# The low-rank gate of a gated linear attention layer in four tiles of the TensorE array, one token quarter per tile

**Trace summary.** The page is one execution under the profiler, slowest core; times in us unless marked ns, Lnnn a source line. Parts: engine busy times, 40 slices in busy tenths (PEclk is TensorE's granted clock), DMA queues, the critical chain, the costliest instruction groups (busy, mean ns, idle before and its releaser), DMA issues.

```text
span 2245.2 us, 35796 instructions; the slowest of 8 cores (2208.8 to 2245.2 us)
## 1 busy us (share of the span) xinstructions
PE 2077.9 (93%) x13449; PEld 1257.7 (56%) x13449; DVE 875.2 (39%) x1348; ACT 498.5 (22%) x914; POOL 289.0 (13%) x318
## 2 busy tenths in 40 slices
PE   6989979998699999976888999999999999999997
PEld 2554434443256444545765666666666666666666
DVE  5153453255567332334543123333333333333336
ACT  3222211224223100454551120101010101011114
POOL 0000001000004010024555520000000000000000
PEclk9999989999799999988998999999999999999999
DMA  9977739637435976524415664424343434343403
GB/s 235 216 187 218 199 85 155 113 51 182 123 72 92 152 120 141 119 65 155 137 65 108 165 105 95 90 61 89 63 85 66 85 67 80 71 80 71 76 20 153
DMA packets 103242, 253.36 MB, mean 113 GB/s; under 512 B 42273, under 2 KB 50353, under 8 KB 95122
## 3 DMA queue, kind: packets, MB, share of 16 engines
q0 software_dynamic: 29040, 136.39, 35.5%
q1 hardware_dynamic: 73746, 114.62, 16.4%
q10 hardware_dynamic: 288, 0.05, 0.0%
HBM read 348.78 MB, written 38.63 MB: 173 GB/s over the span
## 4 chain that ended last, share of the span: by engine, by line
PE 76%; DMA 9%; DVE 5%; issue 4%; ACT 2%; SPq 2%; POOL 1%; DVEq 0%; ACTq 0%; POOLq 0%
PE ps L994 20%; PE ps L1018 20%; PE ps L614 13%; PE ps L622 9%; PE ps L961 4%; DMA xc_n<-xT 3%; PE ps L904 2%; DMA Kt_u<-ck 2%; DMA xs_x<-xo 2%; PE ps L750 1%; PE ps L834 1%; PE ps L726 1%; DMA vscr<-vt_p 1%; DMA xres_o<-xo 1%; POOL ptl_a L1341 1%
## 5 line engine op out<-in xcount | busy, mean ns | idle before, releaser
L1018 PE MATMUL ps<-HT_m,wd_m 128*128 128x348 bf16 (+3 forms) x3072 | 453.7, 310 | 0.3 <-ACT HT_m L1286 0.3
L994 PE MATMUL ps<-A_n,wu_m 128*128 128x348 bf16 (+1 forms) x3072 | 452.7, 310 | 0.0
L994 PEld LDWEIGHTS ps<-A_n,wu_m 128*128 128x128 bf16 x3072 | 300.2, 98 | 151.3 <-issue 0.2
L1018 PEld LDWEIGHTS ps<-HT_m,wd_m 128*128 128x128 bf16 x3072 | 299.9, 98 | 151.6 <-issue 0.6
L1667 DVE TENSOR_TENSOR x1T_o<-x1T_o,ps 128x348 f32<-128x348 f32 (+3 forms) x384 | 195.9, 515 | 238.6 <-PE ps L1018 238.6
L614 PE MATMUL ps<-A_n,Wt_n 128*128 128x348 bf16 (+2 forms) x1536 | 274.9, 338 | 0.0
L1286 ACT ACTIVATE HT_m<-rl_o 128x348 bf16<-128x348 f32 (+1 forms) x192 | 94.4, 492 | 751.5 <-DVE rl_o L1647 751.5
L1647 DVE SCALAR_TENSOR_TENSOR rl_o<-ps,rBo_n 128x348 f32<-128x348 f32 (+1 forms) x192 | 99.6, 519 | 353.9 <-PE ps L994 353.9
L622 PE MATMUL ps<-Wt_n,A_n 128*128 128x512 bf16 (+1 forms) x1008 | 230.5, 387 | 4.6 <-DMA Wt_n<-wflat 2.7
L614 PEld LDWEIGHTS ps<-A_n,Wt_n 128*128 128x128 bf16 x1536 | 151.9, 101 | 109.7 <-issue 12.5
L622 PEld LDWEIGHTS ps<-Wt_n,A_n 128*128 128x128 bf16 (+1 forms) x1008 | 97.3, 99 | 125.3 <-issue 17.7
(11 more groups left out here) (232 smaller groups left out, 1864.3 us busy)
## 6 DMA issues: line engine op xcount, KB each, us to landing
wu_m<-wu_flat POOLq DMA_DIRECT2D x16, 2048.0 KB, 13.1
wd_m<-w_down POOLq DMA_DIRECT2D x16, 2048.0 KB, 25.7
Wt_n<-wflat POOLq DMA_DIRECT2D x26, 1024.0 KB, 15.5
xc_n<-xT SPq DMA_DIRECT2D x48, 512.0 KB, 6.1
Kt_u<-ck POOLq DMA_DIRECT2D x36, 256.0 KB, 6.4
Vt_u<-cv POOLq DMA_DIRECT2D x36, 256.0 KB, 7.2
xt_x<-xr POOLq DMA_DIRECT2D x11, 768.0 KB, 16.0
xres_o<-xo SPq DMA_DIRECT2D x16, 520.0 KB, 4.7
```

Of the source, the lines that this page charges most:

```text
L994: ins = e.o.matmul(ps[:, 0:n], lhsT=ub[:, kc, fc * 128:(fc + 1) * 128], rhs=A[:, kc, c0:c0 + n], start=kc == 0, stop=kc == 15)
L1018: ins = e.o.matmul(ps[:, 0:n], lhsT=wd[g % 2][:, fc, dc * 128:(dc + 1) * 128], rhs=HT[g % 2][:, fc, c0:c0 + n], start=f8 == 0, stop=f8 == 7)
```

**Old kernel.**

| what | value |
|---|---|
| three timed runs | 2248.94, 2396.26, 2549.95 us (median 2396.26) |
| profiled execution | 2246.74 us, span of its slowest core 2245.2 us |
| spans of the 8 cores | 2208.8 to 2245.2 us |
| TensorE matmul busy | 2077.9 us (93%) |
| VectorE, ScalarE, GpSimd busy | 875.2, 498.5, 289.0 us |
| mean granted TensorE clock | 0.965 to 0.973 of full speed |

**Task.**

```python
h = rmsnorm(x, attn_norm_w)                      # (B, T, 2048)
proj = h @ w_in                                  # all projections; glr is 16 columns wide
gq, gk, gv, gg, glr, aq, ak, av = split(proj)
log_a = log_sigmoid((glr @ w_gk_up + b_gk).astype(float32)) / 16    # (B, T, 512): 4 heads x 128
# GLA: S_t = diag(exp(log_a_t)) S_{t-1} + k_t^T v_t ;  o_t = q_t S_t
```

**Modification.** The projection is issued as four matmuls per feature chunk, each for a quarter of the group's tokens and each with its output on its own 32 partitions (0, 32, 64, 96) of one bank, so that `glrT` holds the four token quarters below each other. The product takes rows 32j to 32j+16 of `glrT` and of `wgk`, which the host now lays out four times at steps of 32 rows, and writes the four quarters to four banks. Signals are given once per group and once per head, and no longer per half (or third) of the tokens; `glrT` has two buffers; the own group is cut in four quarters of 260 columns instead of three parts.

```diff
--- before.py
+++ after.py
@@ -262,8 +262,7 @@
 
     def gates(g, early, late):
 
-        early[0] += [("glr", g, 0)]
-        early[1] += [("glr", g, 1)]
+        early[1] += [("glr", g)]
         early[3] += [("Z", g, 0)]
         early[4] += [("E", g, 0)]
         early[5] += [("Z", g, 1)]
@@ -281,14 +280,14 @@
     gates(1, pv[1, 1], gk1)
     pv[1, 1][0].append(("T", 2, 3))
     late1 = gk1[7]
-    late1 += [("T", 1, 3), ("wl", 9), ("hr",), ("glr", 0, 0), ("glr", 0, 1), ("Z", 0, 0), ("E", 0, 0), ("Z", 0, 1), ("E", 0, 1)]
+    late1 += [("T", 1, 3), ("wl", 9), ("hr",), ("glr", 0), ("Z", 0, 0), ("E", 0, 0), ("Z", 0, 1), ("E", 0, 1)]
     for h in range(4):
         if h < 2:
             gk0[2 * h + 1] += [("Z", 0, h + 2)]
             gk0[2 * h + 2] += [("E", 0, h + 2)]
         if h:
             gk0[2 * h + 1] += [("T", 0, h - 1)]
-    gk0[6] += [("glro", 0), ("glro", 1), ("glro", 2)]
+    gk0[6] += [("glr", 3)]
     gk0[7] += [("T", 0, 3), ("Zo", 0), ("ml", 0), ("ml", 1), ("Ek", 0), ("Eq", 0)]
     two += pv[0, 2] + pv[0, 1] + pv[1, 2] + gk2 + pv[1, 1] + gk1 + gk0
     for h in range(4):
@@ -382,7 +381,7 @@
     wo_flat = din("wo_flat", [128, 8 * 4096])
     wu_flat = din("wu_flat", [128, 16 * 8192])
     w_down = din("w_down", [8192, 2048])
-    wgk_d = din("wgk", [17, 512])
+    wgk_d = din("wgk", [128, 512])
     nw_d = din("nw", [128, 42])
     ck_d = din("ck", [4, 2048, 1024])
     cv_d = din("cv", [4, 2048, 1024])
@@ -422,7 +421,7 @@
     nw = A0.alloc("nw", [128, 42], F32)
     epsb = A0.alloc("epsb", [128, 2], F32)
     wgl = A0.alloc("wgl", [128, 16, 16], BF16)
-    wgk = A0.alloc("wgk", [32, 512], F32)
+    wgk = A0.alloc("wgk", [128, 512], F32)
     sbias = A0.alloc("sbias", [128, 48], F32)
     ownW = A0.alloc("ownW", [16, 128], F32)
     rcolo = A0.alloc("rcolo", [128, 9], F32)
@@ -458,7 +457,8 @@
 
     T1 = Arena(nc, AT_START, "t")
     prod = T1.alloc("prod", [128, 1024], F32)
-    glrT = T1.alloc("glrT", [32, NTOK], F32)
+    glrT = T1.alloc("glrT", [128, 260], F32, 2)
+    T1.off = AT_START + 4096 + 4160
     qst = T1.alloc("qst", [128, NTOK], BF16, 2)
     KV_START = T1.off
     kvst = T1.alloc("kvst", [128, 1024], BF16, 2)
@@ -822,16 +822,24 @@
             pe_tm(e, B_PV[c], g, ti * 128, 128, st, S["pv"].at(*k))
             if g == 1 and ti == 7:
                 pe_released(B_PV[c])
-        elif kind in ("glr", "glro"):
-            g, p = k if kind == "glr" else (3, k[0])
-            pe_fm(e, None, 0, 16, g, PARTS[g][p], ("glr", g, p), S["glr"].at(g, p), again=g == 3)
+        elif kind == "glr":
+            g, = k
+            n = NG[g] // 4
+            ps = PS.take(e, st, S["glr"].at(g))
+            e.wait_ge(*S["d_wgl"].at())
+            for kc in range(16):
+                pe_x(e, g, kc, g == 3)
+                for j in range(4):
+                    ins = e.o.matmul(ps[32 * j:32 * j + 16, 0:n], lhsT=wgl[:, kc, :], rhs=hx[g][:, kc, j * n:(j + 1) * n], start=kc == 0, stop=kc == 15)
+            ins.then_inc(*S["full"].hit(*st))
         elif kind in ("Z", "Zo"):
             g, h = k if kind == "Z" else (3, k[0])
-            e.wait_ge(*S["glr1"].at())
-            for p, (c0, n) in enumerate(PARTS[g]):
-                ps = PS.take(e, ("Z", g, h, p), S["e1"].at(g, h, p))
-                e.wait_ge(*S["glr"].at(g, p))
-                e.o.matmul(ps[:, 0:n], lhsT=wgk[0:17, h * 128:(h + 1) * 128], rhs=glrT[0:17, c0:c0 + n], start=True, stop=True).then_inc(*S["full"].hit("Z", g, h, p))
+            n = NG[g] // 4
+            e.wait_ge(*S["glr"].at(g))
+            ps = [PS.take(e, ("Z", g, h, j), S["e1"].at(g, h, j)) for j in range(4)]
+            for j in range(4):
+                ins = e.o.matmul(ps[j][:, 0:n], lhsT=wgk[32 * j:32 * j + 17, h * 128:(h + 1) * 128], rhs=glrT[g % 2][32 * j:32 * j + 17, 0:n], start=True, stop=True)
+            ins.then_inc(*S["full"].hit("Z", g, h))
         elif kind == "gk":
             g, h, p = k
             pe_fm(e, B_GK, h * 128, 128, g, PARTS_PRE[p], st, S["khT"].at(*k))
@@ -1140,10 +1148,10 @@
             if (g, h) != (2, 0) and (g, h) != (2, 1):
                 pz = (g, h - 2) if h >= 2 else (g + 1, h + 2)
                 e.wait_ge(*S["khT"].at(*pz, 1))
-            for p, (c0, n) in enumerate(PARTS_PRE):
-                e.wait_ge(*S["full"].at("Z", g, h, p))
-                e.o.activation(out=lan[h % 2][:, c0:c0 + n], in_=PS.f32("Z", g, h, p)[:, 0:n], func=AF.Exp, scale=-1.0).then_inc(*S["e1"].hit(g, h, p))
-            e.wait_ge(*S["e1"].at(g, h, 1))
+            e.wait_ge(*S["full"].at("Z", g, h))
+            for j in range(4):
+                e.o.activation(out=lan[h % 2][:, j * 256:(j + 1) * 256], in_=PS.f32("Z", g, h, j)[:, 0:256], func=AF.Exp, scale=-1.0).then_inc(*S["e1"].hit(g, h, j))
+            e.wait_ge(*S["e1"].at(g, h, 3))
             e.o.activation(out=lan[h % 2][:], in_=lan[h % 2][:], func=AF.Ln, bias=1.0).then_inc(*S["lan"].hit(g, h))
         elif kind == "E":
             g, h = k
@@ -1168,15 +1176,15 @@
             if h == 0:
                 for q in range(len(VTU) - 3, len(VTU)):
                     e.wait_ge(*S[f"d_vt{VSLOT[q]}"].at(q))
-                e.wait_ge(*S["glr"].at(1, 1))
+                e.wait_ge(*S["glr"].at(1))
                 e.wait_ge(*S["rB"].at("col", 1))
             else:
                 e.wait_ge(*S["ex"].at("k", h - 1))
                 e.wait_ge(*S["ex"].at("q", h - 1))
-            for p, (c0, n) in enumerate(PARTS_OWN):
-                e.wait_ge(*S["full"].at("Z", 3, h, p))
-                e.o.activation(out=lano[:, c0:c0 + n], in_=PS.f32("Z", 3, h, p)[:, 0:n], func=AF.Exp, scale=-1.0).then_inc(*S["e1"].hit(3, h, p))
-            e.wait_ge(*S["e1"].at(3, h, 2))
+            e.wait_ge(*S["full"].at("Z", 3, h))
+            for j in range(4):
+                e.o.activation(out=lano[:, j * 260:(j + 1) * 260], in_=PS.f32("Z", 3, h, j)[:, 0:260], func=AF.Exp, scale=-1.0).then_inc(*S["e1"].hit(3, h, j))
+            e.wait_ge(*S["e1"].at(3, h, 3))
             e.o.activation(out=lano[:], in_=lano[:], func=AF.Ln, bias=1.0).then_inc(*S["lan"].hit(3, h))
         elif kind == "Ek":
             h, = k
@@ -1395,7 +1403,7 @@
         e.wait_ge(*S["sq"].at(g, i))
         if i == 1:
             if g == 0:
-                e.wait_ge(*S["glr"].at(2, 1))
+                e.wait_ge(*S["glr"].at(2))
                 e.wait_ge(*S["pk"].at(2, 0, 3, 1))
             e.o.tensor_add(out=acc, in0=sqb[0][:, 0:m], in1=sqb[1][:, 0:m]).then_inc(*S["acc"].hit(g, i))
         else:
@@ -1463,15 +1471,18 @@
             else:
                 e.wait_ge(*S["full"].at("kT", 1, 3))
             e.o.tensor_mul(out=kvst[n % 2][:, c0:c0 + m], in0=PS.f32(*st)[:, 0:m], in1=rB[g][:, c0:c0 + m]).then_inc(*S["pk"].hit(*k))
-        elif kind in ("glr", "glro"):
-            g, p = k if kind == "glr" else (3, k[0])
-            c0, n = PARTS[g][p]
-            e.wait_ge(*S["full"].at("glr", g, p))
+        elif kind == "glr":
+            g, = k
+            n = NG[g] // 4
+            e.wait_ge(*S["full"].at(*st))
             e.wait_ge(*S["rB"].at(g))
             e.wait_ge(*S["glr1"].at())
-            if g != 2:
-                e.wait_ge(*S["full"].at("Z", 0 if g == 3 else g + 1, 3, 1))
-            e.o.tensor_mul(out=glrT[0:16, c0:c0 + n], in0=PS.f32("glr", g, p)[0:16, 0:n], in1=rB[g][0:16, c0:c0 + n]).then_inc(*S["glr"].hit(g, p))
+            if g in (0, 3):
+                e.wait_ge(*S["full"].at("Z", 2 if g == 0 else 1, 3))
+            for j in range(4):
+                q = slice(32 * j, 32 * j + 16)
+                ins = e.o.tensor_mul(out=glrT[g % 2][q, 0:n], in0=PS.f32(*st)[q, 0:n], in1=rB[g][q, j * n:(j + 1) * n])
+            ins.then_inc(*S["glr"].hit(g))
         elif kind == "Z":
             g, h = k
             c = g * 4 + h
@@ -1873,7 +1884,8 @@
         e = Eng(o)
         e.o.memset(epsb[:, 0:1], EPS)
         e.o.memset(epsb[:, 1:2], float(np.log(SCALE))).then_inc(*S["eps"].hit())
-        e.o.memset(glrT[:], 1.0).then_inc(*S["glr1"].hit())
+        e.o.memset(glrT[0][:], 1.0)
+        e.o.memset(glrT[1][:], 1.0).then_inc(*S["glr1"].hit())
         for st in STEPS:
             pool_step(e, st)
         pool_att(e, 7)
@@ -1920,7 +1932,7 @@
             src = xo_d[i * 128:(i + 1) * 128, :] if g == 3 else xT_d[i * 128:(i + 1) * 128, g * 1024:(g + 1) * 1024]
             e.o.dma_start(out=xc[xs][:, 0:NG[g]], in_=src).then_inc(*S[f"d_xc{xs}"].hit(g, i))
         elif kind == "cst":
-            for dst, src in ((identb[:], identb_d), (identf[:], identf_d), (Um[:], Um_d), (Ub[:], Ub_d), (wgk[0:17, :], wgk_d), (sbias[:], sbias_d), (ownW[:], ownW_d), (rmask[:], rmask_d)):
+            for dst, src in ((identb[:], identb_d), (identf[:], identf_d), (Um[:], Um_d), (Ub[:], Ub_d), (wgk[:], wgk_d), (sbias[:], sbias_d), (ownW[:], ownW_d), (rmask[:], rmask_d)):
                 e.o.dma_start(out=dst, in_=src).then_inc(*S["d_c1"].hit("last"))
         elif kind == "hs":
```

(2 more changed lines are left out.)

**Estimate beforehand.** It took TensorE to set the pace between about 430 and 730 us, though not alone. Of 59 us it saved 30 and gave back a third: 20 us net, so 2,396 less 20 gave 2,376 us, range 2,205 to 2,410.

**Effect.** The edit saved 0.91% of the run time.

| | before | after |
|---|---|---|
| timed runs that enter the ratio | 2243.5 and 2248.9 us | 2221.8, 2227.8, 2228.8 and 2229.1 us |
| ratio, with its 95% interval | 1 | 0.9909 (0.9881 to 0.9937) |
| profiled execution, span of the slowest core | 2245.2 us | 2227.6 us |
| mean of the spans of the 8 cores | 2225.2 us | 2211.9 us |
| TensorE matmul busy | 2077.9 us | 2044.9 us |

The change made the kernel about 20 us faster, 0.9%. The higher times (2316.0, 2396.3 and 2550.0 us of before, 2412.0 us of the changed kernel, where cores 0 to 3 had a granted clock of 0.87 against 0.96 on the others) belong to a disturbed level, and the ratio leaves them out.

The account below looks back on a forecast made before the run.

Parts of the forecast that it names:

- TensorE sets the pace, but not alone: Between about 430 and 730 us TensorE sets the pace, yet waited 16.9 us for p_c and 10.5 us for sums of squares.
- the second pace: In the same stretch, p_c hangs on VectorE and on cached-key transfers, 10.2 and 21.4 us long, so TensorE waits longer.
- Half of the projection's time and half of the product's, 30 us in all: Gate stage: projections halve, 14 us saved; product blocks fall from about 1.91 to 0.9 us, 16 us saved.
- the weight loads: Projection loads double from 32 to 64 on the same rows; the product still needs eight of 0.18 us each.
- A third given back, 10 us: TensorE comes sooner to p_c and waits longer, so a third of the 30 us saved is given back.
- 1 to 3 us for four banks and the four small VectorE products: Added waits before group 0 and a little before the own tokens: four VectorE products, eight banks from a ring of seven.
- The net, 20 us or 0.9%: Whole kernel: about 20 us faster, 0.9%, after a third of the 30 us is given back; within 2% had chance 0.88.
- The way to the other side: Gate stage: tiles run serially, 64 loads set the pace, four banks stall TensorE; 10 to 20 us longer, about 2,412.
- The predicted time of 2,376 us: Whole kernel: the median of three earlier times, 2,396 us, less 20 us.

**Why the prediction was right in its net and wrong in its level.**

**Main cause.** In the kernel before, the gate projection and product took about 59 us of TensorE. In four tiles the projection of 1,024 tokens went from 7.0 to 1.86 us and the product block from 1.91 to 0.64 us, which took 41.5 us off TensorE's work in the mean of the cores. Only about 20 us of it (0.9%, ratio 0.9909 with 0.9881 to 0.9937) reached the end: 16.0 us came back as idle time of TensorE, 8.4 us as busy time under the lower clock. Two reasons stand behind that, and each was run by itself. First, TensorE does not set the pace alone in this stage: with 41 us of the same work left out and no tile at all, the kernel was 28 to 29 us faster (ratio 0.9874, 0.9846 to 0.9902), with 8.0 us more idle time and 3.0 us more under the lower clock; the wait for p_c, an input that the sample attention gets from VectorE and ScalarE, grew from 16.4 to 22.8 us in the mean of the cores (with the change to 20.8). Second, the form in which the tiles are fed costs time: four PSUM banks at once and one signal per group and head, with no tile and no work taken off, made the kernel 0.72% slower (0.47 to 0.96), 10 us in the mean of the cores, of which 3.5 us were idle time and 5.5 us time under the lower clock.

Point by point:

- **TensorE sets the pace, but not alone: right.** The prediction took VectorE and the key transfers for the second pace. With VectorE's multiplications and sums cut to 128 columns in both kernels, the wait for p_c fell from 16.4 to 4.4 us, which shows VectorE's part in it, and the change brought 27.7 us in the mean of the cores where it brings 13.3 with the full work. By the slowest core's times that is 26 us (give or take some 9) against 20, which alone would not tell the two apart. With the change p_c still waited 2.7 us longer there, so VectorE's work on these two steps is not all. The transfers were not tested by themselves.
- **Half of the projection's time and half of the product's, 30 us in all: too small.** It put the projection at 14 us saved and the product at 16; with one of them alone in tiles, TensorE's work fell by 21.7 and by 20.7 us, and by 41.5 with both. The mis-sized step was the weight loads. The prediction held that 64 loads on the same rows, and eight loads of 0.18 us each for the product, would stand in the way. They ran beside one another and beside the matmuls: eight loads of 0.18 us are 1.4 us one after the other, and kept the load side busy for 0.31 us of a block of 0.64.
- **A third given back, 10 us: too small.** In the mean of the cores 28 us of 41.5 came back: 16.0 as idle time, 8.4 under the lower clock, 3.5 behind the stage. By the timed runs it was about 21 us. The lower clock had no term in the prediction.
- **1 to 3 us for four banks and the four small VectorE products: far too small.** The waits that carry these names are 4.9 us on the slowest core (2.2, 1.9 and 0.8), but the structure as a whole, run without tiles, cost 10 us, over half of it under the lower clock. The product alone in tiles took 20.7 us off TensorE and moved the time by nothing (1.0002).
- **The net, 20 us or 0.9%: right, by luck.** Two errors cancelled: 41.5 us were removed where 30 were forecast, and 21 to 28 came back where 10 were.
- **The way to the other side, slower because tiles run one after the other: refuted** by the 0.64 us block. Its second half, that four banks at once stall TensorE, did happen, at a size that the tiles outweighed.
- **The predicted time of 2,376 us: wrong.** The step that failed is the starting point. It took the 20 us from the median of three times that lay 13% apart, 2,396 us, and not from the profiled execution's 2,246.7 us, beside which the two lowest of the kernel's five times lie (2,243.5 and 2,248.9). The same text had the right figure, 2,227 us from the profiled execution, but only to set the lower end of its range; the changed kernel ran at 2,221.8 to 2,229.1. Read beside the 2,246 us that the change is measured against, 2,376 would even say slower.

Here is the stretch in front of group 0 in the changed kernel, where the waits of the new structure and the lower clock stand side by side (timeline of TensorE, and the same time cut where the granted clock changes), and then the key projection's start and the half-clock stretch at the same place of the kernel before:

```profile
586.01 2.03 PE L833 MATMUL ps<-hxB_p,wgl_c 128*16 128x256 bf16 x64
590.21 0.71 PE L841 MATMUL ps<-glrT_t,wgk_c 17*128 17x256 f32 x8 [2.16 <-DVE glrT_t L1484]
591.57 1.24 PE L841 MATMUL ps<-glrT_t,wgk_c 17*128 17x256 f32 x8 [0.65 <-ACT lan_p L1153]
592.74 9.82 PE L614 MATMUL ps<-hxB_p,Wt_n 128*128 128x512 bf16 x32
```

```profile
580.00:591.50 11.50, 8.26 (x117) 5.02 (x115) 7.85 (x11) 0.67 (x3) 3.19 (x6) 1.00 0.69 100
591.50:598.30 6.80, 6.74 (x22) 2.53 (x23) 2.45 (x2) 3.96 (x9) 0.00 (x0) 0.50 1.00 261
598.30:610.00 11.70, 11.70 (x68) 5.32 (x67) 7.41 (x8) 4.56 (x8) 0.00 (x0) 1.00 1.00 261
```

```profile
612.85 9.96 PE L614 MATMUL ps<-hxB_p,Wt_n 128*128 128x512 bf16 x32
...
611.90:618.70 6.80, 6.80 (x16) 2.04 (x15) 2.45 (x2) 3.87 (x5) 0.00 (x0) 0.50 1.00 293
```

The tiles end at 588.0, the product waits 2.16 us for the four scaled quarters, the second product 0.65 us for banks, and then the granted clock is at half, 1.2 GHz, for 6.8 us: the next 32 matmuls take 9.8 us, where 32 take 7.1 us elsewhere. From the start of the projection to the key projection 6.7 us pass (586.01 to 592.74) where 11.2 us passed before (601.66 to 612.85, the projection and two blocks without a gap): 4.5 us gained of the 7.7 that the shorter blocks save there (5.1 and twice 1.27). The kernel before also had a half-clock stretch of 6.8 us at this place, so this one can't be put down to the change; what the change adds shows only in the sum over the stages.

**Open.** Why TensorE spends more time under the lower clock with the new structure. In the mean of the cores the loss to it between the first product and the GLA state product was 11.7 us before, 13.3 with work left out and no tiles, 15.4 and 15.7 with the product or the projection alone in tiles, 17.2 with the structure and no tile, 18.1 with the full change. So it takes no tile to bring most of it about. But with VectorE's work made light it was 8.7 us without and 8.3 with the change, so the structure alone doesn't bring it about either. Each figure is from one execution, and what lies between waits and clock no run separated. Idle time was counted in one profiled execution of each kernel too, and runs on different chips differ by some 10 us in level, so the parts (41.5 off, 11 us to the pace, 10 us to the structure) close on the measured 13 to 20 us only within about 7 us. The price of the structure was measured in a kernel whose TensorE work was not cut, and need not be the same beside the tiles.

**What to carry to other kernels.**

Packing small matmuls into four tiles of the array paid 3.8 and 3.0 times on TensorE, but look at what the packed form asks for: all inputs ready at one moment, several banks free at one moment, one signal in place of several. Measure that structure without the tiles; here it took back a quarter of what the tiles removed. And take the saving through the stage's other paces before it is put on the end: leave the same work out in the old kernel and see what arrives. A prediction starts from one level of the kernel's time: where its few times lie 13% apart, the profiled execution from which the terms were read is a better start than their median.

**What the runs showed of the hardware that was not expected.**

- Four matmuls with 16 columns of weights each, on the same 128 rows of the array and four different column strips, ran 3.8 times as fast as one after the other: 64 matmuls of 256 columns in 1.86 us, 29 ns from one start to the next, each with a weight load of its own of 0.09 us, loads and matmuls overlapping.
- Four f32 products with 17 rows each, eight weight loads of 0.18 us, took 0.64 us for 1,024 columns, against 1.91 us from a single row strip.
- Doing the four quarters one after the other from one strip took 1.92 us (438.56 to 440.48 on core 5, in the kernel with the structure and no tiles), the same as two halves before: quarters cost TensorE nothing by themselves.
- Taking four banks at once and signalling once, with TensorE's work unchanged, put 5.5 us more of the stage's time under the lower of the clock's two levels (17.2 against 11.7 us lost, mean of the 8 cores in one execution of each), more than it added in idle time (3.5 us).
